# Recurrence of an RWKV-7 layer: another order of the products, the transposes and their readers

**Profile.** One profiled execution on the slowest core, in us unless ns is written; L12 is line 12 of the kernel. 1 busy time (PEld: TensorE's weight loads), 2 busy tenths in 40 slices (PEclk: granted clock), 3 DMA queues, 4 the chain that ended last, 5 costly groups with the idle time before them and its releaser, 6 DMA issues.

```text
span 2325.2 us, 42638 instructions
## 1 busy us (share of the span) xinstructions
PE 2240.9 (96%) x16152; PEld 1820.5 (78%) x16152; DVE 1764.8 (76%) x1911; ACT 1145.0 (49%) x1795; POOL 1024.8 (44%) x726
## 2 busy tenths in 40 slices
PE   8999999997999979998999999999999999999998
PEld 6787777775878868886888888788788888887886
DVE  3766798984784466769989998656799898976555
ACT  5656566543444554444444444454554444444543
POOL 4645465572233344536776766100146555541000
PEclk9999999997999989999999999999999999999999
DMA  7374655456556457885434343677743332326774
GB/s 204 93 242 127 198 154 190 136 165 188 156 158 178 137 152 238 269 279 158 157 118 146 121 146 128 220 248 256 236 121 116 102 112 91 113 96 206 246 258 145
DMA packets 435815, 395.54 MB, mean 170 GB/s; under 512 B 59548, under 2 KB 352076, under 8 KB 432332
## 3 DMA queue, kind: packets, MB, share of 16 engines
q1 hardware_dynamic: 407804, 343.06, 47.7%
q10 hardware_dynamic: 27856, 50.34, 6.0%
HBM read 266.97 MB, written 126.35 MB: 169 GB/s over the span
## 4 chain that ended last, share of the span: by engine, by line
PE 55%; DVE 3%; DMA 2%; ACT 1%; issue 1%; SPq 0%; POOLq 0%; ACTq 0%; POOL 0%; DVEq 0%
PE late_bank L133 18%; PE late_bank L135 18%; PE late_bank L134 18%; DMA scratch_a<-p_keep 1%; DVE wt_lo L2914 1%; PE late_bank L2207 1%; ACT wt_hi L2735 1%; DMA o_lo<-scratch_q 0%; DMA raw<-in_w_down 0%; DMA p_keep<-in_w_down 0%; DVE wt_lo L2868 0%; DMA p_keep<-scratch_td 0%; DVE p_ub L2877 0%; DVE x_tile L2176 0%; DVE conv_val L2895 0%
## 5 line engine op out<-in xcount | busy, mean ns | idle before, releaser
L133 PE MATMUL late_bank<-o_hi,wt_hi 128*128 128x512 f32 x1232 | 481.4, 391 | 8.3 <-DVE p_ub L2935 2.7
L134 PE MATMUL late_bank<-o_lo,wt_hi 128*128 128x512 f32 x1232 | 480.5, 390 | 0.0
L135 PE MATMUL late_bank<-o_hi,wt_lo 128*128 128x512 f32 x1232 | 480.4, 390 | 0.0
L432 POOL TENSOR_TENSOR p_w_lo<-p_w_raw,p_w_hi 128x1024 fp32r<-128x1024 f32 x72 | 191.2, 2656 | 211.5 <-ACT p_w_hi L503 211.5
L133 PEld LDWEIGHTS late_bank<-o_hi,wt_hi 128*128 128x128 f32 x1232 | 232.0, 188 | 60.2 <-issue 7.0
L135 PEld LDWEIGHTS late_bank<-o_hi,wt_lo 128*128 128x128 f32 x1232 | 231.9, 188 | 48.2
L134 PEld LDWEIGHTS late_bank<-o_lo,wt_hi 128*128 128x128 f32 x1232 | 231.8, 188 | 47.9
L2605 POOL TENSOR_TENSOR tsum<-raw 128x512 f32<-128x512 f32 x43 | 106.5, 2477 | 357.4 <-DVE p_ub L2955 178.5
L133 PE MATMUL p_ppr<-p_hT_hi,p_w_hi 128*128 128x512 f32 x576 | 232.6, 404 | 0.2 <-POOL p_w_lo L432 0.2
L133 PE MATMUL late_bank<-wt_hi 128*128 128x512 f32 x572 | 223.2, 390 | 6.1 <-DVE wt_lo L2914 4.9
L135 PE MATMUL p_ppr<-p_hT_hi,p_w_lo 128*128 128x512 f32 x576 | 225.8, 392 | 0.0
(11 more groups left out here) (331 smaller groups left out, 4703.1 us busy)
## 6 DMA issues: line engine op xcount, KB each, us to landing
raw<-in_w_up SPq DMA_DIRECT2D x88, 512.0 KB, 5.1
p_w_raw<-in_w_in SPq DMA_DIRECT2D x72, 512.0 KB, 4.0
scratch_a<-p_keep SPq DMA_DIRECT2D x22, 1280.0 KB, 4.5
raw<-scratch_a SPq DMA_DIRECT2D x96, 256.0 KB, 2.9
raw<-scratch_td SPq DMA_DIRECT2D x52, 256.0 KB, 3.7
p_keep<-scratch_a SPq DMA_DIRECT2D x47, 256.0 KB, 3.0
scratch_a<-p_keep SPq DMA_DIRECT2D x44, 256.0 KB, 2.0
raw<-in_w_down SPq DMA_DIRECT2D x44, 256.0 KB, 4.0
```

The lines of the kernel that those rows point to most:

```text
L133: nc.tensor.matmul(out, lhs_hi, rhs_hi, start=start, stop=False, skip_group_check=again)
L134: nc.tensor.matmul(out, lhs_hi, rhs_lo, start=False, stop=False, skip_group_check=again)
L135: return nc.tensor.matmul(out, lhs_lo, rhs_hi, start=False, stop=stop, skip_group_check=again)
L432: nc.gpsimd.tensor_tensor(w_lo[i][:, :, :], w_raw[i][:, :, :], w_hi[i][:, :, :].bitcast(F32), ALU.subtract).then_inc(s_wl, 1)
```

**Starting point.**

| what | before |
|---|---|
| median of 3 runs | 2325.94 us (2320.63 to 2327.68) |
| profiled execution, its own time | 2327.21 us |
| its span | 2325.2 us |
| mean granted clock of TensorE | 0.982 |
| TensorE busy over the span | 2240.9 us (96%) |
| VectorE, ScalarE, GpSimd busy | 1764.8, 1145.0, 1024.8 us |
| first and last `from_state` (L1681) start at | 555.4 and 825.7 us |
| TensorE busy from 730 to 765 us | 33.95 of 35.00 us, granted clock 1.00 |
| TensorE busy from 695 to 730 us | 32.50 of 35.00 us, granted clock 0.85 |
| two successive `from_state(0)` start at | 734.50 and 749.88 us |

**Reference program.**

```python
def step(state, inp):
    r_t, w_t, k_t, v_t, a_t, b_t = inp
    sa = jnp.einsum('bhvk,bhk->bhv', state, a_t)
    state = (state * w_t[:, :, None, :] + sa[..., None] * b_t[:, :, None, :]
             + v_t[..., None] * k_t[:, :, None, :])
    y_t = jnp.einsum('bhvk,bhk->bhv', state, r_t)
    return state, y_t
...
y = (y - mean) * lax.rsqrt(var + GN_EPS) * ln_x_w + ln_x_b   # per head
```

**Change tried.** Three things are edited. In the bank table bk2, z0 and w1 trade banks with bk3 and w0, so that bk0, bk1, bk2, z0 and w1 are in bank 0 and y, bk3 and w0 are in bank 1. On TensorE the transposes bk0, y and bk1 follow one another, and so do bk2 and bk3; `from_r(0)` stands between `from_state(0)` and `to_state(0)`, and the b,k-a,r products are made in `grams(0)`, `grams(1)` and `grams(2)` with `grams(3)` between `from_state` and `to_state` of chunks 1, 2 and 3, none of them after `w_products`. ScalarE reads bk1 ahead of y, copies the output y of the block (`ybank`) ahead of `read_u(3)`, and z0 behind `read_u(3)`.

```diff
-        TURN = {"bk0": 0, "y": 1, "bk1": 0, "bk2": 1, "bk3": 0, "z0": 1, "w0": 0, "w1": 1}
+        TURN = {"bk0": 0, "y": 1, "bk1": 0, "bk2": 0, "bk3": 1, "z0": 0, "w0": 1, "w1": 0}
...
                     if i == N - 1:
                         high_w(1)
+                    if a2:
+                        read_bk(1)
                     if d:
...
                     if a2:
-                        read_bk(1)
+                        read_bk(2)
                     if b:
                         read_u(2)
...
                     if a2:
-                        read_bk(2)
+                        read_bk(3)
                     if c:
...
-                    if a2:
-                        read_bk(3)
-                        read("z0", (z0[:, :, :], wide(H)))
+                    if o:
+                        act.wait_ge(s_yd, ONE + i)
+                        nc.scalar.activation(y[q][:, :, :], ybank, ACT.Copy).then_inc(s_yr, 1)
                     if b:
                         read_u(3)
                     if i == N - 1:
                         high_w(3)
+                    if a2:
+                        read("z0", (z0[:, :, :], wide(H)))
...
-                    if o:
-                        act.wait_ge(s_yd, ONE + i)
-                        nc.scalar.activation(y[q][:, :, :], ybank, ACT.Copy).then_inc(s_yr, 1)
...
                     if b:
                         wait_read(pe, i - 1, "w1")
                         from_state(0)
+                    if o:
+                        from_r(0)
+                    if b:
+                        to_state(0)
                     if a2:
                         bk_transposes(0)
-                    if b:
-                        to_state(0)
-                    if o:
-                        from_r(0)
                     if d:
                         pe.wait_ge(s_yc2, ONE + i - 2)
                         turn("y", ...)
+                    if a2:
+                        bk_transposes(1)
                     if b:
                         from_state(1)
-                    if a2:
-                        bk_transposes(1)
+                    if a1:
+                        grams(0)
                     if b:
                         to_state(1)
                     if o:
                         from_uv()
                     if a2:
                         bk_transposes(2)
+                        bk_transposes(3)
                     if b:
                         from_state(2)
-                    if a2:
-                        bk_transposes(3)
+                    if a1:
+                        grams(1)
                     if b:
                         to_state(2)
...
                     if b:
                         from_state(3)
                     if a1:
-                        grams(0)
+                        for j in range(2, PAIRS):
+                            grams(j)
                     if b:
                         to_state(3)
                     if a2:
                         w_products()
-                    if a1:
-                        for j in range(1, PAIRS):
-                            grams(j)
```

**After the run.** Run time stayed within half a per cent, up by 0.50%.

| | before | after |
|---|---|---|
| median of 13 runs each | 2325.55 us (2319.71 to 2333.76) | 2336.71 us (2327.92 to 2340.03) |
| ratio after to before | | 1.0050, 95% interval 1.0039 to 1.0062 |
| span of the profiled execution | 2325.2 us | 2335.4 us |
| one undisturbed block (y transposes included) | 15.38 us (734.50 to 749.88) | 15.76 us (740.94 to 756.70) |
| blocks 0 and 4, from one `from_state(0)` to the next | 19.54 and 20.87 us | 24.95 and 22.05 us |

The kernel became 0.5% slower, about 11.6 us by the ratio. The time was inside the stated range, on the side of it that had been held a little less likely than no change.

A forecast was written before the change was run, and what follows sets the result against it. The prediction took TensorE to bound the recurrence, the only part touched, so gaps between its jobs count. Its terms, +9 + 2 - 5, were summed to about +5 us, giving 2331 us, between 2322 and 2341 us.

The forecast's parts named there:

- the side of it that had been held a little less likely than no change: Whole kernel: slower by over 0.3%, chance 0.40, against 0.47 for staying within 0.3%.
- terms +9, +2 and -5: Recurrence: w reading uncovered +9 us; second last block and late b, k copies +1 us each; waits for y's reader -5 us.
- TensorE sets the pace: Recurrence: TensorE is busy 33.95 of 35 us; a block takes 15.38 us with its jobs back to back.
- 0.22 - 0.16 + 0.6: Per block: first transpose run 0.22 us more, second about 0.16 us less, uncovered reading of w 0.6 us more.
- The reading of w loses its cover: Behind `w_products`: with the covering 1.6 us of products gone, the next block waits 0.57 us; +9 us over 14 blocks.
- The first run of transposes waits for the reader of bk0: bk1 follows bk0 in bank 0, only y transposes between: the run takes 1.99 instead of 1.77 us, 0.22 us more.
- Late copies of b and k: One or two blocks may wait for these copies, since `grams(0)` comes some 6 us sooner: +1 us.
- The wait for the reader of y goes: Transposes: y is read later, before bk3 rather than bk2; part of 9.1 us of waits should go, about 5 us.
- the way to a faster kernel that started from -9 us: Waits for y's reader vanish, w's reading is half hidden, transpose gaps go: about 2317 us; chance of over 0.3% faster 0.13.
- The second last block: Recurrence: this block has no grams to fill two links of the chain, +1 us.
- VectorE hides some of the loss: Early blocks: VectorE's solve was said to hide some of the added time; no size given.
- Fewer exits from transposes: Five exits from transposes to products per block become two, saving 0.16 us each where no wait takes its place.

**Why the prediction was right in kind and too small.**

The main cause of the measured outcome, +0.50%, is three new waits of TensorE in the recurrence: for ScalarE's reading of w at the start of a block, for its reading of bk0, which shares a bank with bk1, and for GpSimd's copies of b and k, which come late for the b,k-a,r products (`grams`). Each is worth 4 to 5 us, with 2.4 us to either side. Taking all three away brought the ratio from 1.0050 to 1.0001 (0.9990 to 1.0012). The prediction had foreseen all three, and its sum, +5 us (its terms +9, +2 and -5 make +6), was half of what came; that it was no further off is in part luck, as the largest term was twice too large and two others were too small or left out. Point by point:

- **TensorE sets the pace.** It was said that a block of 15.38 us has its jobs back to back. That held: such a block of the kernel before shows no idle time ahead of any of its products. After the change it takes 15.76 us, 0.38 us more, where the prediction's terms for such a block (0.22 - 0.16 + 0.6) make 0.66 us.
- **The reading of w loses its cover, +9 us.** The wait came as forecast, 0.57 us in 14 blocks, 8.0 us in the trace. Its worth was mis-sized: in the kernel before, with only this cover taken away, the time rose by 3.5 us, and giving it back on the changed kernel brought 4.2 us, averaged over the four pairs of kernels that differ in this edit alone (0.16 us per undisturbed block, or 2.2 us, by the traces). The step forgot that the products that had covered the reading of w go somewhere else and cost less there. A set of them took 0.61 us behind `w_products`, but only 0.14 us as the second set between `from_state(3)` and `to_state(3)`. The reason shown is a wait: with no such products between the two, TensorE stands idle for 0.47 us until ScalarE has copied the result of `from_state`, and the stretch to `w_products` takes 1.86 us with none or one set and 2.01 us with two. The first set fills that wait, and the second what is left of it. The Trainium skill, page "TensorEngine Tiling (Array Packing)", section Key Properties, says that tiles of the array operate independently and that different tiles can execute LdWeights and Matmul in parallel. By that rule small products of two jobs may share the array, and the trace agrees as far as it goes: a product of `to_state` and one of `grams` both start at 753.18 us. How much of the low cost comes from that was not tried.
- **The first run of transposes waits for the reader of bk0.** Said to be 1.99 us instead of 1.77 us, by a start of bk1 1.40 us after bk0; measured 1.35 us, and 1.93 us for the run (742.74 to 744.67 us). With bk1 put back behind `from_state(1)` and nothing else changed, the stretch from `from_state(0)` to `from_state(2)` fell from 7.55 to 7.15 us; averaged over the four pairs of kernels that differ in this alone, the time fell by 5.1 us. The prediction's terms give 0.38 us per block for this: 1.99 us for the run as it is, against two exits from transposes at 0.59 us and one set without an exit at 0.59 - 0.16 = 0.43 us. That is right, and over 14 blocks it is 5 us. The sum has nothing for it: the step was priced only against the order before, as +0.22 us for this run and -0.16 us for the second, and neither entered the sum. It also passed over the first three blocks, which have no transposes of y to fill the wait (0.69 us idle instead of 0.25). The Trainium skill, page "Perfetto Trace Analysis", section Optimizing Tensor Performance, says that independent matmul groups should rotate through different PSUM banks, so that their evacuation overlaps the next group's matmuls. The trace agrees: bk0 and bk1 share a bank, and bk1 starts 0.05 us after the reader of bk0 has ended, 0.25 us idle.
- **Late copies of b and k, +1 us.** This term was too small by a factor of four. With the products issued two links of the chain sooner, they waited 6.9 us in block 0 and 4.1 us in block 4; these two blocks together took 47.0 us instead of 40.4 us in the traces. With the first two sets of products late in these two blocks and early in the others, the time fell by 4.5 us, averaged over the four pairs that differ in this alone. By the traces it is block 0 that matters: it took 25.2 us on average of four kernels with early products and 19.2 us of four with late ones, block 4 20.0 and 20.3 us. The timeline of the kernel before had the warning: in block 0 the last copy ended 0.19 us before its first use.
- **The wait for the reader of y goes, -5 us.** It fell from 4.3 to 0.3 us. The 9.1 us on which the term was built counted the same idle time twice, 4.3 us at the products and 4.8 us at their weight loads; so the way to a faster kernel that started from -9 us was not there either. What the 4.0 us are worth was not run alone. The loss of 11.6 us less the 14 us of the three new waits leaves about -2 us for this and all other savings together, with an error larger than that.
- **The second last block, +1 us.** It went from 14.44 to 15.60 us, 0.8 us more than an undisturbed block, as said. That VectorE hides some of the loss agrees with the traces: the wait for its update of the state fell from 10.3 to 6.9 us.
- **Fewer exits from transposes, 0.16 us each.** bk2 and bk3 in one run took 1.02 us instead of 1.18 us, where each set had 0.59 us, as said. Between bk0 and y only 0.09 us was saved (0.50 instead of 0.59 us).

In sum: reading of w +4, first run +5, late copies +4.5 make about +14 us where the ratio says +11.6; the difference is inside the errors of the three. With all three waits gone the kernel took the time of before and not less, though an undisturbed block took 15.21 us instead of 15.38 us. Where these 0.17 us of each block went stays open: block 2, which has no transposes of y, is slower even so (15.31 us against 14.88 us before), the wait of the output projection for VectorE is 3.5 us instead of 0.6 us, and the rest of the disturbances differ from execution to execution.

**What to carry to other kernels.**

When filler work moves from one gap of a dependency chain to another, price both ends: the wait that opens where it stood, and what the work costs where it goes. Where TensorE would wait anyway, as here for 0.47 us between two links, a first set of products costs nothing and a second one, at 0.14 us, a quarter of its 0.61 us elsewhere. Then look in the trace how long before its use each operand of the moved work was ready, in the worst block and not in a typical one; a slack of 0.19 us is no slack. And gather jobs whose results another engine must read only as far as there are banks: the second job in the same bank waits for the reader, here 1.35 us from start to start.

When effects of a few microseconds are wanted from runs that scatter by as much, all combinations of three edits help, as each edit is then measured four times: single steps here ranged from 0.5 to 8 us for what came out as 4 to 5 us.

**What the runs showed of the hardware that was not expected.**

- Products do not always start in the order of the program. `from_state(3)` is issued whole ahead of `grams(2)`, yet the timeline after shows a product of L1726 at 752.20 us and another of L1682 at 752.25 us.
- Leaving transposes for products costs 0.16 to 0.17 us, though no semaphore is waited for: four transposes load their weights in 0.42 us, and the next product starts 0.59 us after they begin. Entering them costs nothing that shows: `to_state` takes 0.61 us from its start to the next job, whether that is the transposes (742.13 to 742.74 us after) or other products (745.82 to 746.43 us). The page "TensorEngine Tiling (Array Packing)" of the Trainium skill, section Key Properties, says that a change of tiling mode drains TensorE; by that rule the entries should show a cost as well, and here the trace agrees for the exits only.
- The view of waits and that of one line can count one idle time at the products and again at the weight loads: 4.3 and 4.8 us became 9.1 us.
